# Window attention of the even layer: the product with the values in three fp32r products, and two buffers moved

## The edit

`split` becomes true for stage `ab`: the exponential is taken twice (once in fp32, once rounded to fp32r), VectorE subtracts the two, the values are split likewise, and three fp32r products (`vh·ph`, `vl·ph`, `vh·pl`) stand in place of one fp32 product. `LAG` is 3 with `split`, 2 without. The turned bias table lies where the first operands of `aa` come later, and their loads wait for its store; the first values of `aa` lie where the first queries of `ab` were, and are loaded with the keys.

```diff
@@ class HeadAhead @@
-        self.q, self.k_ = self.tile("q", [2 * HD, 1, TOK], F32R), self.tile("k", [2 * HD, 1, TOK], F32R)
+        self.q = self.tile("q", [2 * HD, 1, TOK], F32R)
+        self.q_at = self.end
+        self.k_ = self.tile("k", [2 * HD, 1, TOK], F32R)
@@ class DiffAhead @@
-    def __init__(self, k, st, name, end):
+    def __init__(self, k, st, name, end, v_at):
...
-        self.k0, self.v = self.tile("k0", [P, 2, TOK], F32R), self.tile("v", [P, NT, 2 * HD])
+        self.k0 = self.tile("k0", [P, 2, TOK], F32R)
+        self.v = k.nc.alloc_sbuf_tensor_at(f"{name}_v", [P, NT, 2 * HD], F32, offset=v_at)
...
     def load_keys(self, sp):
...
+        sp.dma_start(self.v[:], self.k.vA.rearrange("(t p) d -> p t d", p=P)[:, :, 0:2 * HD]).then_inc(self.vals, 16)
     def load(self, sp):
...
-        sp.dma_start(self.v[:], k.vA.rearrange("(t p) d -> p t d", p=P)[:, :, 0:2 * HD]).then_inc(self.far, 16)
@@ class BiasSpread @@
-        self.turned = sb("pad_turned", [self.HR, GRID_W, GRID_W])
+        self.turned = self.k.nc.alloc_sbuf_tensor_at("pad_turned", [self.HR, GRID_W, GRID_W], F32, offset=self.turned_at)
@@ attend: stores_landed @@
-            if beside is not None:
-                sp.wait_ge(s.bias, 32)
@@ attend: the DMA queue, last pair @@
                     if last and ahead_of is not None:
+                        if beside is not None:
+                            sp.wait_ge(s.bias, 32)
                         ahead_of.load(sp)
@@ attend_diff @@
-                        pe.wait_ge(ahead.far, 16 * 2)
+                        pe.wait_ge(ahead.far, 16)
                         pe.wait_ge(ahead.keys, 16 * 4)
...
-                        pe.wait_ge(ahead.far, 16 * 2)
+                        pe.wait_ge(ahead.vals, 16)
@@ trunk @@
-        ahead_a = DiffAhead(k, st, "ha", ahead_b.end)
+        ahead_a = DiffAhead(k, st, "ha", ahead_b.end, ahead_b.q_at)
...
-               "two", False, HD, k.mix[0], 512, sink=ins["swa_sink"][0], beside=BiasSpread(k, ins["na_rpb"][0]),
+               "two", True, HD, k.mix[0], 512, sink=ins["swa_sink"][0], beside=BiasSpread(k, ins["na_rpb"][0], ahead_a.end),
```

More of the change, by code:

```diff
@@ L168 @@
 class DiffAhead(Ahead):
-    def __init__(self, k, st, name, end):
+    def __init__(self, k, st, name, end, v_at):
         super().__init__(k, st, name, end)
         self.q = [self.tile(f"q{m}", [P, TOK], F32R) for m in range(2)]
-        self.k0, self.v = self.tile("k0", [P, 2, TOK], F32R), self.tile("v", [P, NT, 2 * HD])
+        self.k0 = self.tile("k0", [P, 2, TOK], F32R)
+        self.v = k.nc.alloc_sbuf_tensor_at(f"{name}_v", [P, NT, 2 * HD], F32, offset=v_at)
         self.k1 = k.nc.alloc_sbuf_tensor_at(f"{name}_k1", [P, 2, TOK], F32R, offset=end)
-        self.keys = st.enter_context(k.nc.semaphore(f"{name}_keys"))
-        k.phases.kept.append(self.keys)
+        self.keys, self.vals = [st.enter_context(k.nc.semaphore(f"{name}_{n}")) for n in ("keys", "vals")]
+        k.phases.kept += [self.keys, self.vals]
     def load_keys(self, sp):
@@ L1677, with __init__ @@
     HR = NA_HEADS * RPB_R
-    def __init__(self, k, rpb):
-        self.k, self.rpb = k, rpb
+    def __init__(self, k, rpb, turned_at):
+        self.k, self.rpb, self.turned_at = k, rpb, turned_at
     def tiles(self, sb):
```

## What the kernel has to compute

```python
def gqa_sink_attend(q, k, v, sink, mask=None):
    s = jnp.einsum('bqhgd,bkhd->bhgqk', q, k).astype(jnp.float32) * (q.shape[-1] ** -0.5)
    if mask is not None:
        s = jnp.where(mask, s, -jnp.inf)
    sk = sink.astype(jnp.float32)[None, :, :, None, None]
    m = jnp.maximum(jnp.max(s, axis=-1, keepdims=True), sk)
    e = jnp.exp(s - m)
    p = e / (jnp.sum(e, axis=-1, keepdims=True) + jnp.exp(sk - m))
    return jnp.einsum('bhgqk,bkhd->bqhgd', p.astype(v.dtype), v)
```

## The kernel as it stood

| what | before |
|---|---|
| median of 3 runs | 3715.51 us (3707.64 to 3720.53) |
| profiled execution, its own time | 3707.56 us |
| its span | 3705.8 us |
| mean granted TensorE clock | 0.965 |
| busy share of the span: PE, DVE, ACT, POOL | 94%, 58%, 36%, 5% |
| stage `ab` in the span | about 395 to 603 us |
| stage `aa` in the span | about 603 to 832 us |

### Its profile

How to read it: one execution, slowest core, us unless ns; L and a number is a source line. 1 busy time by engine, 2 the same in 40 slices (tenths; PEclk the granted TensorE clock), 3 DMA queues, 4 the chain that set the end, 5 groups by cost and what they waited for, 6 DMA issues and landing times. The chain is left out here.

```text
span 3705.8 us, 47927 instructions
## 1 busy us (share of the span) xinstructions
PE 3486.1 (94%) x17598; PEld 2844.6 (77%) x17598; DVE 2167.3 (58%) x3192; ACT 1336.3 (36%) x2431; POOL 194.0 (5%) x197
## 2 busy tenths in 40 slices
PE   7999898988999999999979898899999999999998
PEld 4877666877888888888858787576787778888887
DVE  5879666876755444455464464688687553333333
ACT  5543345664511111111145455566565421111111
POOL 1110300000200000000001000000000110000000
PEclk8999899998999999999989999899999999999999
DMA  6667565314322222222233544333444311111112
GB/s 240 207 213 233 123 129 127 94 45 127 97 68 67 65 58 63 71 72 58 64 102 137 192 123 140 72 77 84 88 107 101 102 46 47 51 51 51 51 45 69
DMA packets 433093, 366.45 MB, mean 99 GB/s; under 512 B 104469, under 2 KB 375077, under 8 KB 427813
## 3 DMA queue, kind: packets, MB, share of 16 engines
q1 hardware_dynamic: 432933, 364.36, 34.7%
HBM read 276.60 MB, written 87.69 MB: 98 GB/s over the span
## 5 line engine op out<-in xcount | busy, mean ns | idle before, releaser
L2632 DVE SCALAR_TENSOR_TENSOR xT<-ps,mods,xT 128x1024 f32<-128x1024 f32 x192 | 189.4, 1014 | 355.9 <-PE ps L2873 355.9
L3211 DVE TENSOR_TENSOR e_plain<-e_plain 128x1280 f32<-128x1280 f32 (+1 forms) x64 | 86.9, 1359 | 482.0 <-ACT e_plain L3060 482.0
L2873 PE MATMUL ps<-e_gh,e_w2h 128*128 128x512 f32 x1280 | 352.2, 372 | 5.9 <-DVE e_w2l L3149 3.6
L2873 PE MATMUL ps<-e_gl,e_w2h 128*128 128x512 f32 x1280 | 349.1, 370 | 0.0
L2873 PE MATMUL ps<-e_gh,e_w2l 128*128 128x512 f32 x1280 | 349.0, 370 | 0.0
L3060 ACT ACTIVATE e_plain<-ps 128x1280 f32<-128x1280 f32 (+1 forms) x64 | 72.7, 1135 | 723.0 <-PE ps L2873 718.9
L2873 PE MATMUL ps<-e_hh,e_w1h 128*128 128x512 f32 (+1 forms) x1200 | 327.2, 370 | 0.0
L2873 PE MATMUL ps<-e_hh,e_w1l 128*128 128x512 f32 (+1 forms) x1200 | 327.2, 370 | 0.0
L2873 PE MATMUL ps<-e_hl,e_w1h 128*128 128x512 f32 (+1 forms) x1200 | 327.1, 370 | 0.0
L2873 PEld LDWEIGHTS ps<-e_gh,e_w2h 128*128 128x128 f32 x1280 | 222.3, 188 | 55.2 <-DVE e_gl L3215 8.0
L3008 ACT CAST e_w2h<-e_raw 128x512 fp32r<-128x512 f32 x128 | 79.4, 620 | 495.6 <-PE ps L2873 495.6
(11 more groups left out here) (423 smaller groups left out, 7568.7 us busy)
## 6 DMA issues: line engine op xcount, KB each, us to landing
e_raw<-in_mlp_w SPq DMA_DIRECT2D x64, 512.0 KB, 4.2
e_raw<-in_mlp_w SPq DMA_DIRECT2D x128, 256.0 KB, 3.0
rstd<-in_ada_w SPq DMA_DIRECT2D x64, 384.0 KB, 3.4
e_raw<-in_w_out SPq DMA_DIRECT2D x40, 512.0 KB, 3.9
qkC<-pc_stage SPq DMA_DIRECT2D x72, 192.0 KB, 2.7
hT<-pb_hb SPq DMA_DIRECT2D x10, 1024.0 KB, 5.4
pa_hb<-hT SPq DMA_DIRECT2D x10, 1024.0 KB, 7.0
qkA<-pa_stage SPq DMA_DIRECT2D x20, 512.0 KB, 3.6
```

The costliest lines, as they stand in the source:

```text
L2632: ins = k.nc.vector.scalar_tensor_tensor(out=x, in0=ps, scalar=k.mods[:, layer, gate, bass.ds(n, 1), w], in1=x, op0=ALU.mult, op1=ALU.add)
L2873: mm = pe.matmul(k.ps[:, SB * (e % 2) + b, 0:n], w[:, e % 2, f], m[:, f, c0:c0 + n], start=(f == 0 and x == 0), stop=(f == nf - 1 and x == 2))
L3211: nc.vector.tensor_tensor(g, g, g, ALU.mult).then_inc(s.sqg, 1)
```

## Forecast, written ahead of the run

VectorE was to bound the 20 of 32 steps with rough scores, TensorE the others: pairs of 51 to 53 us instead of 48, about 15 us over four, plus 1 us at the end, giving 3,730 us (3,714 to 3,743).

## Measured

The kernel now needs 0.67% more time.

The kernel after takes 3734.4 us (median of 4 runs, 3733.18 to 3737.14), the kernel before beside it 3711.8 us: a ratio of 1.0067, 95% interval [1.0048, 1.0087], or 22.6 us more.

The account below looks back on a forecast made before the run.

Parts of the forecast that it names:

- a pair would follow the unequal steps and not the averages: Even local attention: with VectorE bound in 20 of 32 steps, a pair of heads takes 51 to 53 us instead of 48.
- VectorE, with 47 us of work a pair, would come above TensorE's 44: Even local attention: 17.7 us of subtractions per pair raise VectorE from 29.5 to 47 us, above TensorE's 44.
- VectorE needs nearly 2 us in each step with a rough maximum: Even local attention: in the 20 of 32 steps where rough scores come, VectorE needs nearly 2 us a step.
- TensorE leads in the other steps: Even local attention: in steps without rough scores TensorE sets the time; ScalarE, at 37 us a pair, is not the bound.
- the first pair costs what the others cost: Even local attention: about 15 us more over four pairs, each 51 to 53 us instead of 48, none set apart.
- the longer lag costs 1 us at the end, and nothing else: End of the even local attention: the longer lag adds 1 us.
- the moved buffers cost nothing: Moved table and values: no cost; the table's store is issued by 468 us, before loads at 559, and values land in time.
- TensorE would save 4 us a pair: Product with the values: three fp32r passes take 0.66 to 0.7 us against 0.87, so TensorE's 48 us a pair becomes 44.
- The strongest way to the other side: Even local attention: VectorE's queue runs level over the steps, TensorE stays the bound at 45 us a pair, giving 3,704 us.

## Looking back

### Why the prediction was right, and where its terms were not

The main cause, shown: the split puts 17.7 us of subtractions per pair on VectorE and a second exponential per step on ScalarE, and these two lead in turn where TensorE led before. The stage of windowed attention took 203.3 us before and 225.6 after. With both taken back (one exponential a step, subtractions of 32 columns only) and the three products and the longer lag kept, it takes 203.2 us. With the narrow subtractions alone it takes 215.0, with the single exponential alone 218.8. A second exponential alone, put beside the plain product, costs 7.4 us. That the stage without both comes out at the time of before is partly a balance: its first pair of heads is 2.5 us longer than before, and each of the others 0.6 to 1.0 us shorter.

The forecast was 3,730 us, 15 us slower than the 3,715.5 known then; measured were 3,734.4 against 3,711.8 beside it, 22.6 us more. The four pairs of heads took 7.7, 4.7, 4.7 and 5.0 us more and the end 0.2, where the forecast had 3 to 5 us for each pair and 1 for the end.

- That a pair would follow the unequal steps and not the averages: held. A middle pair was forecast at 51 to 53 us and took 52.3 to 52.5.
- That VectorE, with 47 us of work a pair, would come above TensorE's 44: mis-sized. It was busy for 42.7 us, TensorE for 43.2. The 17.7 us of added subtractions were counted in full, but records of VectorE overlap their neighbours by about 0.08 us on each side (a reduce recorded as 0.82 us is followed by a dependent operation 0.86 us after its start, but a 0.55 us subtraction by a reduce after 0.47). That the pair came out inside its range is in part luck: this term was too large by 4.5 us, and ScalarE's part, told below, was missing.
- That VectorE needs nearly 2 us in each step with a rough maximum: held as an average, at 1.7 to 2.7 us between most of the wide ones, almost without a wait of VectorE. But the steps of 1.7 us took 1.7 before too. The time came in six steps a pair, 1.5 to 1.7 us before and 2.4 to 2.7 after, which hold a subtraction and also the normalisation of a finished block of queries.
- That TensorE leads in the other steps: failed. ScalarE leads there. At 33 of 52 us it looked harmless by its average; but at the border of two blocks it has two exponentials, the row of maxima, the rounded values and the last block's sums in a row. From the last rough maximum before a head's end to the next it went from 5.3 to 6.2 us, and falls to 5.4 with one exponential a step.
- That the first pair costs what the others cost: mis-sized. It cost 7.7 us more than before, against 4.7 in each middle pair. While GpSimd spreads out the bias table, VectorE's subtractions and diagonals take 0.36 to 0.42 us longer each. The diagonals took 0.71 to 0.73 us beside the copies from 446 to 451 us before the change too, and yet the maxima there followed each other after 1.6 to 1.7 us, as in the later pairs. With the copies given to the DMA queue, the first 19 intervals between rough maxima of the first pair took 53.0 us instead of 56.6. TensorE's granted clock doesn't tell these two kernels apart: it is 0.50, the lower level of 1.2 GHz, from 406 to 416 us and 0.98 and 0.99 in the 10 us after it in both. It does tell them from the kernel before, where it rose at 411 us. With one exponential and narrow subtractions the first pair still took 2.5 us more than before; so the copies on full subtractions are not the whole of it, and what the 5 us more at the lower clock cost was not separated.
- That the longer lag costs 1 us at the end, and nothing else: mis-sized. From the last maximum to the end of the stage it was 0.2 us. But the lag also moves VectorE's normalisations one step later, into the six steps named above. With one exponential and narrow subtractions those six are still 3.4 us longer in the third pair than before, while the four that lost a normalisation away from the borders are 2.7 us shorter. The lag was not changed alone in any run, so what it costs by itself is not shown.
- That the moved buffers cost nothing: held. Alone they leave the stage at 203.3 us.
- That TensorE would save 4 us a pair: its work did shrink. Three fp32r products of 512 columns start 0.23 us apart, 0.69 us in all, where the fp32 product took 0.87. But even with the loads of the other two engines mostly gone a pair gained only 0.6 to 1.0 us, and in the third pair the gain lay at the borders of blocks inside a head (4.5 us before, 3.8 to 3.9 then). In stretches with rough maxima the intervals without a normalisation stay at 1.7 us as before: TensorE makes the next rough scores only when VectorE has taken the maximum of the last, for there is one place for them. Whether a second place would free the rest was not tried. The narrow subtractions, 0.18 us each, are still in that measurement.

The strongest way to the other side, VectorE's queue running level over the steps with TensorE as the bound, did not occur: VectorE waited 6.9 us a pair for the second exponential at the borders and could not use that time.

### What to carry to other kernels

When work moves from the engine that bounds to two others, cost it by stretch: who leads where the extra work of a block border falls, and who leads between the borders. Busy shares of 82% (VectorE) and 63% (ScalarE) hid two bounds in turn here. With the subtractions or the second exponential taken back alone the stage gained 10.6 and 6.8 us, with both 22.4. A longer lag between steps also moves the work of a block's end, so look where it lands: here part of it went from borders where VectorE waited into stretches where it led. Before VectorE is loaded up to the bound, look for GpSimd work in the same stretch, because a slowdown that hid in the intervals between maxima before cost 3.6 us of the first pair once VectorE had the subtractions.

### What the runs showed of the hardware

A VectorE operation that reads SBUF can be held up by copies of GpSimd. The subtraction of 384 columns went from 0.55 to 0.97 us, that of 256 from 0.42 to 0.83, the 128-column diagonal from 0.29 to 0.65, while a maximum over 640 columns of PSUM kept its 0.81 to 0.82 us and the one-column `ab_nm`, which reads SBUF, its 0.21. GpSimd's sixteen copies of one spread slowed in turn, from 9.0 us before to 10.5 us after. The Trainium skill, "SBUF — State Buffer", section "SBUF: two separate sides", says that VectorE and GpSimd share one pair of SBUF ports as an exclusive lock, which is held for a whole instruction, and that an operation of VectorE takes part in it when it has two SBUF inputs or runs in a mode that uses two ports. The traces agree for the subtractions, which have two SBUF inputs. They show the same delay for the diagonal, whose second operand is one value a partition; whether it ran in a two-port mode no run here shows.
